# Masks and the first tile's features kept on chip, another order of a turn's steps, alternated low-rank products

### Which function is being tuned?

```python
u = rmsnorm(h, norm1_g) * (1.0 + scale1) + shift1
p = u @ w_in
p_rw, p_fx = p[..., :RW_COLS], p[..., RW_COLS:]
y_rw = rwkv7_time_mix(p_rw, ...)
y_fx = fox_attention(p_fx, ...)
h = h + gate1 * (concatenate([y_rw, y_fx]) @ w_o)
...                                     # squared-ReLU MLP, final rmsnorm
# in rwkv7_time_mix
p = p + (prev - p) * mu_shift
r, k, v, wd, ad, gd = _split(p, RW_SPLITS)
logw = -jax.nn.softplus(-(w0 + jnp.tanh(wd) @ w_up_decay)) - 0.5    # low-rank product 1
a = jax.nn.sigmoid(a0 + ad @ w_up_a)                                # low-rank product 2
def step(S, inp):                        # scanned over 2048 tokens, 8 heads of 64
    S = S * w_t + (S @ -kk_t) (kk_t * a_t) + v_t k_t
    return S, S @ r_t
```

### What was edited?

The folded masks and the feature tile get SBUF buffers that live across the first boundary. The first stage writes the folded masks there itself and loads the features of tile 0 early, so the masks' way through HBM and the first load of the mix are gone. The loads at the start of the mix come in another order; the modulation row's first part is done one turn later, and the small forget-gate tiles lie in its buffer. TURN is reordered (Ta, Nb, A2d, Ea and p0 to p7 move), and the two low-rank products of step A1b are issued in alternation.

```diff
-        per = {**per, **mask_views(masks)}
+        folded = folded_mask_views(per["folded"])
+        per = {**per, **mask_views(masks), **{n: folded[n] for n in PLAIN}}
...
-                    pool.drain().then_inc(masks_built, 1)
+
+                    for half in (slice(0, C), slice(C, P)):
+                        pool.drain()
+                        pool.tensor_copy(per["folded"][half, 0:N_PAIRED * C].rearrange("p (n m) -> p n m", m=C),
+                                         masks[half, 0:N_PAIRED * P].rearrange("p (n m) -> p n m", m=P)[:, :, half])
+                    pool.drain()
...
+                def load_first():
+
+                    for r in range(MM):
+                        sp.wait_ge(st_stored[r], 16 * len(range(r, 2 * NK, MM)))
+                    sp.dma_start(per["pt"][:, WT:RT - 3, :],
+                                 dr["prw"][WT * P:(RT - 3) * P, 0:P].rearrange("(m p) n -> p m n", p=P)
+                                 ).then_inc(first_loaded, 16)
+                    sp.dma_start(per["pt"][:, RT - 3, :], dr["prw"][(RT - 3) * P:(RT - 2) * P, 0:P]
+                                 ).then_inc(first_loaded, 16)
 
...
+                        if g == 2 and j == 0:
+                            load_first()
...
-                sp.wait_ge(masks_built, 1)
-                sp.dma_start(dr["masks"], masks).then_inc(masks_stored, 16)
-                sp.wait_ge(masks_stored, 16)
+                sp.wait_ge(first_loaded, 32)
...
-        spare = qk[:, :, :].rearrange("p b n -> p (b n)")
+        spare = adas[:, :, :].rearrange("p k n -> p (k n)")
...
-        TURN = [("S0", 1), ("A1a", 2), *side("Nb", "za"), ("A3c", 1), ("S1", 1), ("A3d", 1), *side("w0", "zb"), ("A1c", 2),
-                ("W2", 1), ("X0", 0), *side("w1", "zc", "Ta", "ad0"), *inv("g0", "g1"), ("U0", 0), *side("w2", "zd"),
-                ("A1b", 2), *inv("t0", "t1"), ("D0", 0), *side("w3", "ze", "La"), ("A1t", 2), *side("p0", "p1", "p2"),
-                *inv("g2", "g3"), ("A1u", 2), ("X1", 0), *side("ad1", "zf"), *inv("t2", "t3"), ("A2a", 2),
-                ("A1d", 2), *side("p3", "p4", "zg"), *inv("g4", "g5"), ("U1", 0), ("A2s", 2), ("I0", 2), ("A2m", 2),
-                ("Yv", 0), *inv("t4", "t5"), ("D1", 0), ("Yu", 0), ("A2f", 2), ("A2g", 2), ("A2v", 2), *side("p5", "p6", "p7"),
-                *inv("g6", "g7"), ("A2k", 2), *side("Ea", "ad2"), ("A2b", 2), ("A2c", 2),
-                ("OUT1", 0), ("A2d", 2), *inv("t6", "t7"), ("A3b", 2), ("A3a", 2), ("OUT2", 0), *side("Tb"),
+        TURN = [("S0", 1), ("A1a", 2), *side("za", "Ta"), ("A3c", 1), ("S1", 1), ("A3d", 1), *side("w0", "zb"), ("A1c", 2),
+                ("W2", 1), ("X0", 0), *side("Nb", "w1", "zc", "ad0", "p0", "p1"), *inv("g0", "g1"), ("U0", 0),
+                *side("w2", "zd"), ("A1b", 2), *inv("t0", "t1"), ("D0", 0), *side("w3", "ze", "La"), ("A1t", 2),
+                *side("p2", "p3"), *inv("g2", "g3"), ("A1u", 2), ("X1", 0), *side("ad1", "zf"), *inv("t2", "t3"),
+                ("A2a", 2), ("A1d", 2), *side("p4", "p5", "zg"), *inv("g4", "g5"), ("U1", 0), ("A2s", 2), ("I0", 2),
+                ("A2m", 2), ("Yv", 0), *inv("t4", "t5"), ("D1", 0), ("Yu", 0), ("A2f", 2), ("A2g", 2), ("A2v", 2),
+                *side("p6", "p7"), *inv("g6", "g7"), ("A2k", 2), ("A2b", 2), ("A2c", 2), *side("Ea", "ad2"),
+                ("OUT1", 0), *inv("t6", "t7"), ("A2d", 2), ("A3b", 2), ("A3a", 2), ("OUT2", 0), *side("Tb"),
...
+                sp.sem_inc(p_loaded.sem, 32)
                 sp.dma_start(wud[:, :], io["w_up_decay"]).then_inc(lora_loaded, 16)
                 sp.dma_start(wua[LORA:P, :], io["w_up_a"]).then_inc(lora_loaded, 16)
-                load_p(0)
+                load_raw(0)
+                load_u(0)
+                load_u(1)
                 sp.dma_start(fz, dr["forget"].rearrange("h (t n) -> (h t) n", n=P)).then_inc(small_loaded, 16)
                 for h in range(NH):
                     rows = slice(h * NT, (h + 1) * NT)
                     sp.dma_start(fb[rows, :], io["b_f"][h:h + 1].partition_broadcast(NT)).then_inc(small_loaded, 16)
                     sp.dma_start(fv[rows, :], io["valid"].rearrange("(t o) -> t o", o=1)).then_inc(small_loaded, 16)
-                load_raw(0)
-                load_u(0)
-                for c in range(2):
-                    paired = dr["masks"][CHUNK[c], 0:N_PAIRED * P].rearrange("p (n m) -> p n m", m=P)
-                    sp.dma_start(masks[CHUNK[c], 0:N_PAIRED * C].rearrange("p (n m) -> p n m", m=C),
-                                 paired[:, :, CHUNK[c]]).then_inc(masks_loaded, 16)
-                sp.dma_start(masks[:, N_PAIRED * C:], dr["masks"][:, N_PAIRED * P:]).then_inc(masks_loaded, 16)
-                load_u(1)
-                sp.wait_ge(init_done, 1)
-                load_ada(0)
                 sp.dma_start(gqk[:, 0, :], io["q_norm_g"].partition_broadcast(P)).then_inc(gq_loaded, 16)
                 sp.dma_start(gqk[:, 1, :], io["k_norm_g"].partition_broadcast(P)).then_inc(gq_loaded, 16)
-                sp.dma_start(wug0[:, :], io["w_up_g"][0:P, :]).then_inc(late_loaded, 16)
-                sp.dma_start(wug1[:, :], io["w_up_g"][P:GLORA, :]).then_inc(late_loaded, 16)
-                sp.dma_start(gnw[:, 0, :], io["gn_g"].partition_broadcast(P)).then_inc(late_loaded, 16)
-                sp.dma_start(gnw[:, 1, :], io["gn_b"].partition_broadcast(P)).then_inc(late_loaded, 16)
+
+                def load_late():
+                    sp.dma_start(wug0[:, :], io["w_up_g"][0:P, :]).then_inc(late_loaded, 16)
...
-                    elif step == "AL" and j < NADA:
-                        sp.wait_ge(ada_done, j + 1)
-                        sp.dma_start(dr["ada"][:, j * AC:(j + 1) * AC], adac[:, :]).then_inc(ada_stored, 16)
-                        if j + 1 < NADA:
-                            load_ada(j + 1)
+                    elif step == "AL" and j == 0:
+                        sp.wait_ge(init_done, 1)
+                        sp.wait_ge(fneg_stored, 32)
+                        load_ada(0)
+                        load_late()
+                    elif step == "AL" and j <= NADA:
+                        sp.wait_ge(ada_done, j)
+                        sp.dma_start(dr["ada"][:, (j - 1) * AC:j * AC], adac[:, :]).then_inc(ada_stored, 16)
+                        if j < NADA:
...
                         pe.wait_ge(th_ready.sem, th_ready.this(i, 1))
-                        pe.wait_ge(tr_ready.sem, tr_ready.last(i, 2))
-                        for j in range(WT):
-                            mm = pe.matmul(bk[2][:, j * P:(j + 1) * P], wud[:, j * P:(j + 1) * P], th[:, :],
-                                           start=True, stop=True)
-                        mm.then_inc(zw_done.sem, 1)
                         pe.wait_ge(tr_ready.sem, tr_ready.last(i, 3))
                         for j in range(WT):
-                            mm = pe.matmul(bk[3][:, j * P:(j + 1) * P], wua[LORA:P, j * P:(j + 1) * P],
+                            zw = pe.matmul(bk[2][:, j * P:(j + 1) * P], wud[:, j * P:(j + 1) * P], th[:, :],
+                                           start=True, stop=True)
+                            za = pe.matmul(bk[3][:, j * P:(j + 1) * P], wua[LORA:P, j * P:(j + 1) * P],
                                            pt[LORA:P, RT - 3, :], start=True, stop=True)
-                        mm.then_inc(za_done.sem, 1)
+                            if j == WT - 1:
+                                zw.then_inc(zw_done.sem, 1)
+                                za.then_inc(za_done.sem, 1)
                     elif step == "A1d":
 
...
                             if n:
                                 pe.wait_ge(unit_taken, n)
-                            else:
-                                pe.wait_ge(fneg_ready, 1)
...
-                    elif step[:2] == "ad" and j < NADA:
+                    elif step[:2] == "ad" and 0 < j <= NADA:
...
+FIRST = {"folded": [P, FOLD_COLS], "pt": [P, RT, P]}
```

More of the change, by code:

```diff
@@ L178, in block_project_rw @@
         mod_done, mod_ready = sem("c_mod_done"), sem("c_mod_ready")
-        valid_loaded, masks_built, masks_stored = sem("c_valid_loaded"), sem("c_masks_built"), sem("c_masks_stored")
+        valid_loaded, first_loaded = sem("c_valid_loaded"), sem("c_first_loaded")
         ada_loaded = [sem(f"c_ada_loaded{c}") for c in range(NMC)]
@@ L638, in block_mix @@
         sig = lambda n, per_turn=1, step=1: Signal(sem(n), per_turn, step)
-        masks = sb("r_masks", [P, FOLD_COLS])
-        per = {**per, **folded_mask_views(masks)}
+        per = {**per, **folded_mask_views(per["folded"])}
         identc = sb("r_identc", [P, C])
@@ L645, in block_mix @@
         hw0, ha0, hka, ohka = (sb(n, [P, WT]) for n in ("hw0", "ha0", "hka", "ohka"))
-        pt = sb("r_pt", [P, RT, P])
+        pt = per["pt"]
         adas, adab, adac = sb("r_adas", [P, KT, AC]), sb("r_adab", [P, AC]), sb("r_adac", [P, AC])
@@ L683, in block_mix @@
         fbk = bk[1]
```

(48 more changed lines are left out.)

### What does the profiler show before the change?

The page is one execution under the profiler, slowest core; times in us unless marked ns, Lnnn a source line. Parts: engine busy times, 40 slices in busy tenths (PEclk is TensorE's granted clock), DMA queues, the critical chain, the costliest instruction groups (busy, mean ns, idle before and its releaser), DMA issues. The chain is left out here.

```text
span 1572.1 us, 35329 instructions; the slowest of 8 cores (1524.6 to 1572.1 us)
## 1 busy us (share of the span) xinstructions
PE 1347.2 (86%) x14675; PEld 1187.5 (76%) x14675; DVE 809.5 (51%) x1450; ACT 587.0 (37%) x1384; POOL 287.3 (18%) x336
## 2 busy tenths in 40 slices
PE   3599999980689898889899999978975798799997
PEld 3599999980578777778778888767863677689996
DVE  4553323101555555666656565644555687465554
ACT  0365445212233323333433332322221587254442
POOL 3515220001222212222211111122021032000000
PEclk9999999975798888999889999988988899889999
DMA  7584533217432443332253333430436996166660
GB/s 228 161 250 135 186 125 131 83 43 187 119 126 71 145 127 127 113 105 77 102 181 127 127 127 127 136 134 16 140 120 131 243 206 181 68 203 186 191 197 27
DMA packets 166373, 216.50 MB, mean 138 GB/s; under 512 B 12284, under 2 KB 136214, under 8 KB 164406
## 3 DMA queue, kind: packets, MB, share of 16 engines
q1 hardware_dynamic: 166214, 214.25, 45.1%
HBM read 164.58 MB, written 49.64 MB: 136 GB/s over the span
## 5 line engine op out<-in xcount | busy, mean ns | idle before, releaser
L439 PE MATMUL p_m<-p_uth,p_whi 128*128 128x256 f32 (+2 forms) x688 | 198.7, 289 | 13.7 <-DVE p_utl L545 13.1
L439 PE MATMUL p_m<-p_utl,p_whi 128*128 128x256 f32 (+2 forms) x688 | 197.4, 287 | 0.0
L439 PE MATMUL p_m<-p_uth,p_wlo 128*128 128x256 f32 (+2 forms) x688 | 196.8, 286 | 0.0
L1311 ACT COPY r_gt<-r_b 128x256 f32<-128x256 f32 x160 | 59.6, 372 | 273.1 <-PE r_b L1107 267.3
L1193 PE MATMUL r_b<-f_whi,f_uth 128*128 128x512 f32 x288 | 130.5, 453 | 17.6 <-issue 15.1
L1107 PEld LDWEIGHTS r_b<-r_tm,r_sc 64*64 64x64 f32 x2560 | 92.4, 150 | 63.4 <-DVE r_tm L1466 35.4
L439 PEld LDWEIGHTS p_m<-p_uth,p_whi 128*128 128x128 f32 (+2 forms) x688 | 126.5, 184 | 16.1 <-DVE p_utl L545 13.2
L1107 PE MATMUL r_b<-r_tm,r_sc 64*64 64x64 f32 x2560 | 104.4, 238 | 37.7 <-DVE r_tm L1466 31.9
L439 PEld LDWEIGHTS p_m<-p_utl,p_whi 128*128 128x128 f32 (+2 forms) x688 | 126.4, 184 | 2.0
L439 PEld LDWEIGHTS p_m<-p_uth,p_wlo 128*128 128x128 f32 (+2 forms) x688 | 126.3, 184 | 2.0
L1194 PE MATMUL r_b<-f_wlo,f_uth 128*128 128x512 f32 x288 | 119.3, 414 | 0.0
(11 more groups left out here) (316 smaller groups left out, 3272.1 us busy)
## 6 DMA issues: line engine op xcount, KB each, us to landing
m_raw<-in_w_mlp SPq DMA_DIRECT2D x32, 1024.0 KB, 5.7
f_uth<-scratch_uh SPq DMA_DIRECT2D x36, 512.0 KB, 7.6
f_utl<-scratch_ul SPq DMA_DIRECT2D x36, 512.0 KB, 8.8
r_adas<-in_w_ada SPq DMA_DIRECT2D x16, 1024.0 KB
scratch_prw<-p_stage SPq DMA_DIRECT2D x77, 128.0 KB, 1.9
p_xs<-in_x SPq DMA_DIRECT2D x8, 1024.0 KB, 6.5
scratch_uh<-p_uth SPq DMA_DIRECT2D x8, 1024.0 KB, 9.2
scratch_ul<-p_utl SPq DMA_DIRECT2D x8, 1024.0 KB, 11.5
```

The source lines that it names most:

```text
L439: mm = pe.matmul(out, w(wp, k), up[:, b, :, k, :], start=(k == 0 and a == 0), stop=(k == KT - 1 and a == 2), skip_group_check=True)
L1311: act.copy(gt[:, hs, :], bk[4 + n % QN][:, 0:QH * C].rearrange("p (h n) -> p h n", h=QH)).then_inc(gt_ready.sem, 1)
```

### What were the times without the change?

| | |
|---|---|
| time, median of 3 runs | 1575.69 us (1565.59 to 1579.87) |
| profiled execution: its time / its span on core 1, the slowest | 1573.86 us / 1572.1 us |
| spans of the 8 cores | 1524.6 to 1572.1 us |
| busy share of the span | PE 86%, PEld 76%, DVE 51%, ACT 37%, POOL 18% |
| mean granted TensorE clock, core 1 | 0.913 of full speed |
| DMA | 216.50 MB, mean 138 GB/s |

### What happened to the run time?

Slower: a run takes 0.91% more time than it did.

| | before | changed |
|---|---|---|
| time, median of 10 runs | 1578.28 us (1565.59 to 1632.77) | 1592.58 us (1585.11 to 1677.1) |
| ratio | | 1.0091, 95% interval 1.006 to 1.0122 |
| profiled execution, slowest core | 1572.1 us | 1585.2 us (core 7) |
| mean span of the 8 cores | 1546.9 us | 1568.7 us |

The change made the kernel 0.9% slower.

The account below looks back on a forecast made before the run. TensorE was taken to set the mix's pace, with two waits a turn and a lowered clock, and latency to bound the boundary. Gains of 24 us (boundary) and 59 us (turns) sum to 83 us: 1493 us, between 1450 and 1545.

Parts of the forecast that it names:

- p0 and p1 fill TensorE's wait; A2d behind t6 and t7 fills the other.: In each mix turn, TensorE's waits of 2.87 us before g0 and 1.61 us before A2d would be filled.
- Nb behind W2: In a mix turn, it takes one normalisation out of VectorE's way to the transposed inverse; no size of its own.
- A2d as a filler: In each mix turn, A2d placed behind t6 and t7 fills TensorE's 1.61 us wait for the row of norms.
- new waits will appear: In the mix turns, a reason, with later turns having no Nb, to count only 40% of the gains, 59 us.
- Up to 70 us of waits and 79 us of clock, together 59 us taken: Mix: at most 4.5 us a turn over 16 turns, plus up to 9% of 880 us from the clock; 40% counted.
- The boundary, 8 + 16 = 24 us: At the boundary, the mix starts some 8 us sooner without the masks' store; p0 comes about 20 us after its start.
- The alternated products are inside that.: In the mix turns, the alternated products' gain was counted within the 59 us, with no size of its own.
- The other side: In the turns, earlier Ta and late norms cost 108 us against 83 gained, ending near 1600 us; chance of slower 0.05.

### Why was the prediction wrong?

The forecast was 1493 us with 0.89 for faster; measured were 1592.58 us, 0.9% slower than before (ratio 1.0091, 1.006 to 1.0122).

**The main cause.** The change moved the first matmuls of a turn's projection, p0 and p1, ahead of the inverse step g0, and left the load of their input where it was in SyncE's order: behind the next tile's feature load and the store of the modulation row's part, which both wait for VectorE late in the turn. In a traced turn the load was issued at 541.42 us and p0 could start at 549.40; over the kernel TensorE waited 67.3 us in 17 places for it (54.8 to 73.6 us on the eight cores). Time at the lower clock came with it: 134.9 us at 1.2 GHz in 15 turns, against 97.2 in the traced execution of before, which was one of its best. Nearly all of the loss lies in the value turns, those of the later half, which project value units: 45.4 us each against 40.3. In the key turns, those of the first half, the new wait stands in the place of an old one. With the load issued right behind p7, the last matmul that reads the buffer it fills, and nothing else altered, the wait was 5.0 us, the time at 1.2 GHz 51.7 us, and the kernel took 1493.39 us, 5.2% less than before. With p0 to p7 put back and the rest of the change kept, it took 1521.69 us. So the changed kernel is slower by this wait and the clock that it costs; all else in it together is a gain.

Point by point:

- *"p0 and p1 fill TensorE's wait; A2d behind t6 and t7 fills the other."* This is the step that failed. The waits for the transposed inverse and for the row of norms are indeed gone. But it took p0 for work that is ready at any time, and put the landing of its operand at nothing. In the kernel before, the load was issued at 879.96 us in one turn and p0 ran at 890.28, so 10.3 us of slack stood against a landing time of 8.8 us (the median of these loads in the profile of before); 1.5 us could be given away, and the change took 5.7, from 890.28 to the turn's g0 at 884.63. The difference of 4.2 us is near the waits of 2.7 to 4.8 us that came in the value turns. In a key turn the new wait only took the place of the old one of 2.87 us (46.1 us a turn against 45.5). In value turns 9 to 14 of the kernel before there was no wait ahead of g0 at all (TensorE busy 77.3 of 80 us, clock 0.98), so there it was pure loss. The forecast had read both waits off one key turn and counted them for all.
- *Nb behind W2.* With p0 to p7 alone put back, TensorE's wait ahead of g0 was 17.3 us in all, against 28.7 with the whole turn order of before in the changed kernel: the moves of Nb, Ta, Ea and A2d together bring that. They were not run apart.
- *A2d as a filler.* It brought next to nothing: 18.7 us of waits ahead of A2d went, and those ahead of g8 rose from 5.4 to 25.2 us. TensorE came to g8 sooner, while VectorE took up the product that g8 needs hardly sooner (5.1 us behind the start of p7's last matmul against 5.5 in a traced turn), behind the norm sum of the evacuated unit and the modulation part. This wait stayed in the fastest kernel (26.0 us).
- *"new waits will appear"*, covered by taking 40% of the sum: a discount on a gain is no look for a wait. The wait that came, 67.3 us, was larger than the 59 us that the discount left, and could be named from the trace of before.
- *Up to 70 us of waits and 79 us of clock, together 59 us taken.* Both bounds carried one stretch of key turns over to the whole mix. In the 15 traced turns of before TensorE was idle for 55.4 us in all, and the 97.2 us at 1.2 GHz could give back at most half, 48.6 us. In the kernel with the load moved, 15 turns were 51.2 us shorter than before, so that the 59 us taken were near what this order can bring when its load is in time, as 40% of bounds that were too high. That the forecast time and that kernel's time agree to the microsecond is chance: the boundary was taken too high as well.
- *The boundary, 8 + 16 = 24 us.* Measured 15.0 us, from the projection's last sum to the first scan. The first term is there but for 0.8 us (the mix begins 2.9 us after the last store, against 10.1). In the second, p0 came not 20 but 25.1 us after the start of the mix, since VectorE waits until 371.61 for the small forget loads, which come behind all large ones; against the 40.0 of before that is still 14.9 us, near the 16 counted. But the preparation of tile 0, on which the turns hang, gained less: its scan came 34.0 us after the start and not 41.5.
- *"The alternated products are inside that."* They had no term of their own. The step does get shorter, 1.10 us against 1.64 at the upper clock (493.88 to 494.98 in the kernel with the load moved, 886.63 to 888.27 before), and the matmuls of the two products, on rows 0 to 63 and 64 to 127 of the array, now start within 10 ns of each other. The Trainium skill says in "TensorE: Matmul & The Clock Gate", Part 3 (packing small matmuls), that matmuls in different row groups run at once; the trace agrees. But alone in the kernel before they brought nothing (ratio 1.0034, 1.0 to 1.0069), while the mean clock of the whole kernel fell from 0.913 to 0.902. In the changed order they look like a gain: with the products in series again the changed kernel took 1603.52 us and not 1592.58, though the intervals of the two ratios overlap.
- *The other side.* It was put down to the earlier turning step Ta, which would wait for ScalarE's evacuation, and to late norms, 1600 us. The time nearly came, by luck, as its mechanism did not: TensorE waited 0.8 us in all for that evacuation, and with the load moved the same order took 1493.39 us.

On the order of loads, the Trainium skill has in "DMA: Bandwidth & Descriptors", in the part on the anatomy of one DMA, that a semaphore wait of a transfer is made on the issuing sequencer before dispatch. The trace agrees as far as it goes: the load stands in the queue of SyncE behind the feature load and the modulation's store in both turns shown, though its own buffer is free at p7, some 15 us sooner (p7 ends near 526 us, the load leaves at 541).

Open are two things: by what the alternated products lengthen the spells at the lower clock in the old order, and what the boundary part alone is worth in the kernel's time (1559.12 to 1596.59 us in four runs).

### What carries over to other kernels?

Before work is moved forward to fill a wait, look up when its operands land: issue time from the DMA queue's timeline plus landing time, against the new start. If the slack is smaller than the move, the load has to move with it, and in a kernel whose engines follow one static order that means a step on another engine. A phase of the loop that has no wait gains nothing from the filler and pays the full price; work out the sum for each phase by itself. And ask what the engine waits for next: a filler that only brings it sooner to the next wait gains nothing.

### What did the runs show of the hardware?

A shorter product went with a worse clock of TensorE. With two float32 products of 64 rows in alternation and no other edit, the step shrank by a third and the waits stayed (55.1 us idle against 55.4), but the mean clock of the whole kernel fell from 0.913 (12 executions, 0.909 to 0.918) to 0.902 (10 executions, 0.895 to 0.908). In the traces, the time at 1.2 GHz in 15 turns was 155.6 us, and 156.5 in a second kernel with these products and the old order; the two kernels with the products in series and the old order have 97.2 and 105.7. In the changed order this did not show: 134.9 us with the alternated products, 149.7 with those in series. Why is not known.

Stalls of 1.5 to 5 us in each turn went with time at the lower clock, and where the longest was removed most of that went too: one moved load took away 52.3 us of idle time and 83.2 of 134.9 us at 1.2 GHz.
